# Inverses in 32x32 tiles, and all low parts of the mixer's weights on DVE

## What was changed

- The masks for the merges become 32x32 blocks, repeated down the partitions.
- The inverse and its transpose are kept as the diagonal 32x32 blocks, those of both 128-token tiles and four heads in one array; the merges 2 to 5 are done on these with 32x32 matmuls, and the last merge (32 to 64) takes the block below the diagonal, turned apart.
- ACT, DVE and POOL do one operation for each merge where they did two to six; POOL also writes zeros to the full `u`.
- The sums for the layer norm's mean are made in four strips of 32 columns, each over a quarter of the tiles, with one closing matmul by ones and a copy between them.
- No slot's low part is made by POOL any more (`on_pool` is false everywhere).
- The gates' thread is taken first among ACT's and DVE's threads; one more `yield` stands in them; the last norm of the attention starts in the step in which its heads end; ACT loads the logarithm's table earlier; the addition of half the logarithms needs no product of its own.

```diff
         for g in range(2):
             for part in range(3):
-                product(("w_in", part, g), "w_in_2", part * GW + g * COLS, 2 if g or part else 0)
+                product(("w_in", part, g), "w_in_2", part * GW + g * COLS, 0)
         for b in MOBA_BLOCKS:
-            product(("moba", b), "w_in_2", 4 * GW + 2 * NG + b * COLS, 2)
+            product(("moba", b), "w_in_2", 4 * GW + 2 * NG + b * COLS, 0)
         for g in range(2):
-            product(("w_in", 3, g), "w_in_2", 3 * GW + g * COLS, 2)
+            product(("w_in", 3, g), "w_in_2", 3 * GW + g * COLS, 0)
         for half, b in W_OUT_ORDER:
-            product(("w_out", half, b), "w_out_2", b * COLS, 2, half * GW, GW)
+            product(("w_out", half, b), "w_out_2", b * COLS, 0, half * GW, GW)
...
     def add_to_mean(b):
         bank = k.bank.at("mean")
         pe.wait_ge(*k.dve_done.at("u", b))
-        for t in range(b * PT, (b + 1) * PT):
-            done = pe.matmul(bank[:, 0:T], k.m("ones"), k.u[:, t, :], start=t == 0, stop=t == KT - 1)
...
+        pe.wait_ge(*k.dve_done.at("u", b + 1))
+        for n in range(CT):
+            t, rows = b * PT + n, slice(n * STRIP, (n + 1) * STRIP)
+            done = pe.matmul(bank[rows, 0:T], k.m("ones")[:, 0:STRIP], k.u[:, t, :], start=b == 0, stop=b == D // PAIR - 2)
...
+    def mean():
+        pe.wait_ge(*k.act_done.at("strips of mean"))
+        pe.matmul(k.bank.at("mean")[:, T:2 * T], k.m("ones"), k.mean, start=True, stop=True).then_inc(*k.pe_done.mark("mean"))
+        yield
...
+    in_blocks = [(t, h, r) for t in range(TT) for h in heads for r in BLOCKS]
+    pairs = [(BLOCKS[0], BLOCKS[1]), (BLOCKS[2], BLOCKS[3])]
+    in_pairs = [(t, h, *pair) for t in range(TT) for h in heads for pair in pairs]
...
     for n in LEVELS:
-        for t in range(TT):
-            bank = open_bank("y", g, n, t)
-            pe.wait_ge(*k.pool_done.at("off", g, n, t))
-            pe.wait_ge(*k.dve_done.at("inv", g, n - 1, t))
-            for h, r in in_halves:
-                done = pe.matmul(by_head(bank)[r, h, r], k.off[t][r, h, r], k.decay[t][r, h, r], start=True, stop=True)
-            done.then_inc(*k.pe_done.mark("y", g, n, t))
-        yield
-        for t in range(TT):
...
-            if n < 6:
-                bank = open_bank("inv step", g, n, t)
-                for h, r in in_halves:
-                    done = pe.matmul(by_head(bank)[r, h, r], u[r, h, r], y[r, h, r], start=True, stop=True)
...
-            bank = open_bank("u step", g, n, t)
-            for h, r in in_halves:
-                done = pe.matmul(by_head(bank)[r, h, r], y[r, h, r], u[r, h, r], start=True, stop=True)
...
+        bank = by_block(open_bank("y", g, n))
+        pe.wait_ge(*k.dve_done.at("inv", g, n - 1))
+        if n < 6:
+            pe.wait_ge(*k.pool_done.at("off", g, n))
+            for t, h, r in in_blocks:
+                done = pe.matmul(bank[r, 0, t, h, :], k.off[r, 0, t, h, :], inv_u[r, 0, t, h, :], start=True, stop=True)
+        else:
+            pe.wait_ge(*k.act_done.at("a across", g))
+            for t, h, first, second in in_pairs:
+                done = pe.matmul(bank[second, 0, t, h, :], k.a_blocks[first, 1, t, h, :], inv_u[first, 0, t, h, :], start=True,
+                                 stop=True)
...
+        if n < 6:
+            for t, h, r in in_blocks:
+                pe.matmul(bank[r, 0, t, h, :], inv_u[r, 1, t, h, :], y[r, t, h, :], start=True, stop=True)
+            for t, h, r in in_blocks:
+                done = pe.matmul(bank[r, 1, t, h, :], y[r, t, h, :], inv_u[r, 1, t, h, :], start=True, stop=True)
+        else:
+            for t, h, first, second in in_pairs:
+                done = pe.matmul(bank[first, 1, t, h, :], y[second, t, h, :], k.u_t[t][second, h, second], start=True, stop=True)
...
-def in_turn(heads, depth):
+def in_turn(heads, depth, then=None):
...
-                k.dve_beside.start(dve_gates(k, dve))
+                k.dve_beside.start_first(dve_gates(k, dve))
```

More of the change, by code:

```diff
@@ L51, in rel_buckets @@
     return np.where(distance < max_exact, distance, np.minimum(large, BUCKETS - 1))
-MASKS = ["identity", "ones", "cumsum", "same_chunk", "causal_neg", "merge1"] + [f"merge{n}_t" for n in range(1, 7)]
+BLOCK = 32
+MASKS = ["identity", "ones", "cumsum", "same_chunk", "causal_neg", "blocks_1", "blocks_2", "half_identity"]
+BLOCK_MASKS = ["identity", "merge1"] + [f"merge{n}_t" for n in range(1, 6)]
 BIAS_W = 384
@@ L68, in masks @@
     out["causal_neg"] = np.where(same & (i >= j), 0, NEG).astype(np.float32)
-    for n in range(1, 7):
+    i, j = i[:BLOCK], j[:, :BLOCK]
+    blocks = [i == j]
+    for n in range(1, 6):
         m = ((i >> n) == (j >> n)) & (((i >> (n - 1)) & 1) == 1) & (((j >> (n - 1)) & 1) == 0)
-        if n == 1:
-            out["merge1"] = m.astype(np.float32)
-        out[f"merge{n}_t"] = m.T.astype(np.float32)
+        blocks += [m, m.T] if n == 1 else [m.T]
+    blocks = np.concatenate(blocks + [np.zeros((BLOCK, BLOCK), bool)], axis=1).astype(np.float32)
+    for n in range(2):
+        out[f"blocks_{n + 1}"] = np.tile(blocks[:, n * P:(n + 1) * P], (P // BLOCK, 1))
     return np.stack([out[k] for k in MASKS], axis=1)
@@ L271, in m, with block_mask @@
         return self.mask[:, MASKS.index(name), :]
+    def block_mask(self, name):
+        n = BLOCK_MASKS.index(name)
+        at = n * BLOCK % P
+        return self.m(f"blocks_{n * BLOCK // P + 1}")[:, at:at + BLOCK]
     def buffers(self):
@@ L339, in buffers @@
         flat = lambda n: self.work[:, n].rearrange("p t h n -> p (t h n)")
+        by_block = lambda x: x.rearrange("p (s t h n) -> p s t h n", t=TT, h=CT, n=BLOCK)
+        self.inv_u = by_block(flat(0)[:, 0:CT * P])
+        self.y = by_block(flat(0)[:, CT * P:CT * P + CT * P // 2])
         self.sums_by_row = flat(1)[:, 0:2 * T]
         self.qk_squares = [flat(n).rearrange("p (h t) -> p h t", h=CT) for n in (1, 2)]
-        off = self.sq_buf[0].rearrange("p k t -> p (k t)").rearrange("p (t h n) -> p t h n", t=TT, h=CT)
-        self.off = [off[:, t] for t in range(TT)]
+        off = self.sq_buf[0].rearrange("p k t -> p (k t)")
+        self.a_blocks, self.off = by_block(off[:, 0:CT * P]), by_block(off[:, CT * P:CT * P + CT * P // 2])
         self.kb, self.kd = (by_token(b) for b in self.tmp_buf)
@@ L934, in add_to_mean @@
         pe.wait_ge(*k.dve_done.at("u", b))
-        for t in range(b * PT, (b + 1) * PT):
-            done = pe.matmul(bank[:, 0:T], k.m("ones"), k.u[:, t, :], start=t == 0, stop=t == KT - 1)
-        if b == D // PAIR - 1:
-            done.then_inc(*k.pe_done.mark("mean"))
+        pe.wait_ge(*k.dve_done.at("u", b + 1))
+        for n in range(CT):
+            t, rows = b * PT + n, slice(n * STRIP, (n + 1) * STRIP)
+            done = pe.matmul(bank[rows, 0:T], k.m("ones")[:, 0:STRIP], k.u[:, t, :], start=b == 0, stop=b == D // PAIR - 2)
+        if b == D // PAIR - 2:
+            done.then_inc(*k.pe_done.mark("strips of mean"))
     for b in range(D // PAIR):
@@ L951, in pe_conformer @@
                 pe.wait_ge(*f)
-        if b >= 3:
-            add_to_mean(b - 3)
+        if b in (4, 6):
+            add_to_mean(b - 4)
     def sums_of_layer_norm():
-        yield from idle(2)
+        yield from idle(3)
         bank, free = k.bank.take("variance")
@@ L965, in next_means @@
         yield from idle(4)
-        for b in range(D // PAIR - 3, D // PAIR - 1):
-            add_to_mean(b)
+        add_to_mean(D // PAIR - 4)
         yield
@@ L970, in pe_conformer @@
     pe_plain_product(k, pe, ("keys",), k.mem_scaled, lambda g: [k.act_done.at("scaled", "mem_norm", g)])
-    add_to_mean(D // PAIR - 1)
+    add_to_mean(D // PAIR - 2)
+    def mean():
+        pe.wait_ge(*k.act_done.at("strips of mean"))
+        pe.matmul(k.bank.at("mean")[:, T:2 * T], k.m("ones"), k.mean, start=True, stop=True).then_inc(*k.pe_done.mark("mean"))
+        yield
+    k.pe_beside.start(mean())
     k.pe_beside.start(sums_of_layer_norm())
@@ L1068, in act_conformer @@
         act_hi(k, act, i)
+    act.wait_ge(*k.pe_done.at("strips of mean"))
+    act.activation(k.mean, k.bank.at("mean")[:, 0:T], ACT.Copy).then_inc(*k.act_done.mark("strips of mean"))
     act.wait_ge(*k.pe_done.at("mean"))
-    act.activation(k.mean, k.bank.at("mean")[:, 0:T], ACT.Copy, scale=1.0 / D).then_inc(*k.act_done.mark("mean"))
+    act.activation(k.mean, k.bank.at("mean")[:, T:2 * T], ACT.Copy, scale=1.0 / (STRIP * D)).then_inc(*k.act_done.mark("mean"))
     k.bank.give(("mean",), k.act_done)
@@ L1555 @@
 LEVELS = range(2, 7)
+BLOCKS = [slice(i * BLOCK, (i + 1) * BLOCK) for i in range(P // BLOCK)]
 HALVES = [slice(0, CHUNK), slice(CHUNK, P)]
@@ L1560, in state_of, with by_block, in_all @@
     return k.u_t[0] if c % 2 else k.state
+def by_block(bank):
+    return bank.rearrange("p (s t h n) -> p s t h n", s=2, t=TT, h=CT)
+def in_all(mask, n):
+    return mask.unsqueeze(1).broadcast_to([P, n, BLOCK])
 def half_of(c):
@@ L1610, in pe_delta @@
```

(112 more changed lines are left out.)

22 lines of the change are left out of this document (11 added, 11 removed).

## The computation

```python
def conformer_conv(h, w_in, b_in, dw, dw_b, ln_g, ln_b, w_out, b_out):
    ...
    u = causal_dwconv(u, dw) + dw_b
    u = jax.nn.silu(layernorm(u, ln_g, ln_b))   # mean over 2048 features
    return u @ w_out + b_out

def gated_delta_rule(q, k, v, g, beta):         # chunks of C = 64 tokens, 8 heads
    ...
    A = jnp.where(tri_strict, jnp.einsum('bhnid,bhnjd->bhnij', kb, k) * decay, 0.0)
    T = lax.linalg.triangular_solve(eye + A, jnp.broadcast_to(eye, A.shape), left_side=True, lower=True)
    u = jnp.einsum('bhnij,bhnjd->bhnid', T, v * beta[..., None])
    w = jnp.einsum('bhnij,bhnjd->bhnid', T, kb * jnp.exp(G)[..., None])
    ...

def hybrid_mixer(x, norm_g, w_in, ...):
    proj = h @ w_in                             # 2048 x 7184
    qkv_a = jax.nn.silu(causal_dwconv_2(qkv_a, gdn_conv_w))
    o_a = gated_delta_rule(...)
    o_b = moba_attention(...)
    return o @ w_out
```

## The kernel as it stood

| what | before |
|---|---|
| median of the runs | 2437.91 us |
| the profiled execution, its span | 2435.58 us, 2433.9 us |
| PE busy | 2403.1 us (99%) |
| DVE busy | 1660.3 us (68%) |
| ACT busy | 1129.2 us (46%) |
| POOL busy | 254.0 us (10%) |
| `w_lo` on DVE (L498), whole span | 640 x 1249 ns |
| taps of the first block (L1142), 128x256 | 480 x 476 ns |
| 1113 to 1200 us: PE, DVE busy | 80.41, 64.33 of 87 us |
| 1200 to 1300 us: PE, DVE busy | 99.34, 74.11 of 100 us |
| 1300 to 1400 us: PE, DVE busy | 95.82, 60.92 of 100 us |
| 1400 to 1500 us: PE, DVE busy | 100.00, 43.78 of 100 us |
| 1500 to 1620 us: PE, DVE busy | 116.63, 52.07 of 120 us |
| 1620 to 1700 us: PE, DVE busy | 78.39, 61.75 of 80 us |

### Profiler output for the unedited kernel

One profiled execution on the slowest core, in us unless ns is written; L12 is line 12 of the kernel. 1 busy time (PEld: TensorE's weight loads), 2 busy tenths in 40 slices (PEclk: granted clock), 3 DMA queues, 4 the chain that ended last, 5 costly groups with the idle time before them and its releaser, 6 DMA issues.

```text
span 2433.9 us, 37736 instructions
## 1 busy us (share of the span) xinstructions
PE 2403.1 (99%) x15408; PEld 2139.0 (88%) x15408; DVE 1660.3 (68%) x2284; ACT 1129.2 (46%) x1517; POOL 254.0 (10%) x125
## 2 busy tenths in 40 slices
PE   9999999999999999999999999999999999999998
PEld 8888799888888888889997998998888888888886
DVE  5998756666666666678776544368776767667677
ACT  4000445544544544564636456556443444444444
POOL 0000000000000000002442533430000101000000
PEclk9999999999999999999999999999999999999999
DMA  7446456666666656555444455455666666666663
GB/s 251 152 143 208 141 184 190 191 189 192 190 190 191 190 182 197 190 184 150 139 114 122 123 156 156 156 186 159 192 187 193 186 193 186 193 188 192 189 191 129
DMA packets 379754, 428.10 MB, mean 176 GB/s; under 512 B 16536, under 2 KB 328128, under 8 KB 379584
## 3 DMA queue, kind: packets, MB, share of 16 engines
q1 hardware_dynamic: 374464, 421.58, 56.0%
q10 hardware_dynamic: 5120, 4.12, 0.6%
HBM read 423.54 MB, written 3.67 MB: 176 GB/s over the span
## 4 chain that ended last, share of the span: by engine, by line
PE 93%; DVE 3%; ACT 2%; issue 1%; DMA 1%; SPq 0%; ACTq 0%; DVEq 0%
PE product L590 39%; PE product L592 20%; PE product L539 19%; PE product L564 10%; PE product L561 1%; ACT w_hi L491 1%; DMA w_raw<-in_cc_w_in 1%; DVE w_lo L498 0%; DVE x_residual L647 0%; PE small L1634 0%; PE small L1648 0%; DVE heads L2325 0%; ACT h_operand L813 0%; DVE scratch L723 0%; PE small L1644 0%
## 5 line engine op out<-in xcount | busy, mean ns | idle before, releaser
L491 ACT ACTIVATE w_hi<-w_raw 128x1024 fp32r<-128x1024 f32 x708 | 747.5, 1058 | 816.6 <-PE product L592 574.7
L498 DVE TENSOR_TENSOR w_lo<-w_raw,w_hi 128x1024 fp32r<-128x1024 f32 x640 | 798.0, 1249 | 480.9 <-ACT w_hi L491 480.4
L590 PE MATMUL product<-h_operand,w_hi 128*128 128x512 f32 x2496 | 867.6, 393 | 1.1 <-DVE x_residual L794 1.1
L592 PE MATMUL product<-h_operand,w_lo 128*128 128x256 f32 x2496 | 694.9, 278 | 0.0
L590 PEld LDWEIGHTS product<-h_operand,w_hi 128*128 128x128 f32 x2496 | 467.5, 187 | 107.3 <-DVE x_residual L794 1.4
L592 PEld LDWEIGHTS product<-h_operand,w_lo 128*128 128x128 f32 x2496 | 470.1, 188 | 0.1
L590 PE MATMUL product<-mlp_hidden,w_hi 128*128 128x512 f32 x1024 | 355.3, 394 | 0.0
L506 POOL TENSOR_TENSOR w_lo<-w_raw,w_hi 128x1024 fp32r<-128x1024 f32 x68 | 172.1, 2531 | 1399.2 <-ACT w_hi L491 1399.2
L592 PE MATMUL product<-mlp_hidden,w_lo 128*128 128x256 f32 x1024 | 283.6, 277 | 0.0
L590 PE MATMUL product<-mid_operand,w_hi 128*128 128x512 f32 x704 | 244.3, 390 | 0.0
L539 PE MATMUL product<-h_operand,w_hi 128*128 128x256 f32 x1280 | 240.7, 289 | 0.3 <-DVE w_lo L498 0.3
(11 more groups left out here) (320 smaller groups left out, 2492.8 us busy)
## 6 DMA issues: line engine op xcount, KB each, us to landing
w_raw<-in_mlp_w SPq DMA_DIRECT2D x256, 512.0 KB, 3.7
w_raw<-in_w_in SPq DMA_DIRECT2D x112, 512.0 KB, 3.8
w_raw<-in_w_gate SPq DMA_DIRECT2D x88, 512.0 KB, 3.6
w_raw<-in_w_up SPq DMA_DIRECT2D x88, 512.0 KB, 4.0
w_raw<-in_w_down SPq DMA_DIRECT2D x88, 512.0 KB, 3.4
w_raw<-in_cc_w_in SPq DMA_DIRECT2D x128, 256.0 KB, 2.9
w_raw<-in_w_out SPq DMA_DIRECT2D x32, 512.0 KB, 4.1
w_raw<-in_cc_w_out SPq DMA_DIRECT2D x28, 512.0 KB, 4.6
```

The source lines that it names most:

```text
L491: act.activation(k.w_hi[i % SPLIT], raw_of(k, i), ACT.Copy).then_inc(*k.act_done.mark("w_hi", i))
L498: dve.tensor_tensor(k.w_lo[i % SPLIT], raw_of(k, i), k.w_hi[i % SPLIT].bitcast(F32), ALU.subtract).then_inc(*k.dve_done.mark("w_lo", i))
L590: pe.matmul(out, hi[:, kk, n], x.both[:, kt].rearrange("p a t -> p (a t)"), start=s == 0 and kk == 0, stop=False, skip_group_check=True)
L592: done = pe.matmul(out[:, 0:T], lo[:, kk, n], x.hi[:, kt, :], start=False, stop=last and kk == WIDE_K - 1, skip_group_check=True)
```

## Measured

Run time stayed within half a per cent, down by 0.29%.

| | before | after |
|---|---|---|
| median | 2436.36 us (2434.12 to 2449.68, 20 runs) | 2429.65 us (2422.42 to 2441.06, 20 runs) |
| ratio, 95% interval | | 0.9971 (0.996 to 0.9981) |
| span of the profiled execution | 2433.9 us | 2427.0 us |
| PE, DVE, POOL busy | 2403.1, 1660.3, 254.0 us | 2395.6, 1658.4, 59.5 us |
| 1113 to 1160 us of the span: PE busy | 43.53 of 47 us | 47.00 of 47 us |

The account below looks back on a forecast made before the run. TensorE was taken to bound the kernel, busy 2403.1 of 2433.9 us. Gains of 5 (inverses), 5 (mean) and 4 us (waits) summed to 14, giving 2424 us, range 2406 to 2441.

Parts of the forecast that it names:

- the class within 0.5%: Whole kernel: the case that its time stays within 0.5% of the kernel before; chance 0.38.
- The inverses: TensorE's small products in the mixer: 1856 records at 17 ns, some 31 us against 34.8 plus 2; gain about 5 us.
- The route to the slower side: Inverses on TensorE: small tiles don't overlap further, 29 ns a record, 54 us in all; kernel 2450 us; slower had 0.12.
- The mean in strips: Layer norm's mean on TensorE: 2.3 us plus half a microsecond for the closing matmul, against 8.0; gain 5 us.
- The low parts on DVE: POOL's 68 low parts: 85 us more DVE work, mostly paid by lost delays; 4 us fewer waits, shared with the gates.
- The gates first: Mixer's gates taken first: together with the low parts on DVE, a gain of 4 us in waits.

## Review

### Why the prediction was right in direction and too large

The prediction was 2424 us, 12 to 14 less than before, with 0.5 on a gain of over 0.5%; measured were 2429.65 us, 6.7 less (0.29%), inside its range of 2406 to 2441 but in the class within 0.5%, which had 0.38. The main cause of the measured outcome is TensorE's shorter work for the inverses, 11.4 us; the rest of the change gave 3.1 us, and 8.0 us were lost again because it moved a buffer to a place where TensorE's matmuls on it are slower. With the buffer 64 bytes higher the kernel was 14.5 us faster than before. That this is the forecast's 14 us is luck: the inverses gave twice their 5 us, all else a third of its 9. These differences of medians are uncertain by 3 to 5 us each.

- **The inverses: mechanism right, size too small.** The prediction held that four 32x32 tiles on different rows run side by side and put a record at 17 ns instead of 39, for a gain of 5 us. The merges took 21.7 us of TensorE where they had taken 34.8, and with the transposes 24.6 us where they had taken 37.2, which is 13.3 ns a record. With all of the change but the inverses the kernel took 2433.14 us, and with them and the buffer 64 bytes higher 2421.69: 11.4 us. The Trainium skill, page "TensorE: Matmul & The Clock Gate", section "Part 3: Packing small matmuls — row/col tiling", states that loads and matmuls on tiles of different row groups overlap; the trace agrees: a matmul's record lasts 195 ns, and with four tiles in turn the merges' records fill 12.3 ns each, against 39 with two larger tiles. The route to the slower side, tiles that overlap no further at 29 ns a record, did not come.
- **The mean in strips: about right.** TensorE's time for it went from 8.0 to 3.2 us, as forecast (5 us). The lead in the first block was 3.8 us in the changed kernel's trace, and 0.8 to 4.0 in four other kernels with the same code there. In the three with 0.8 to 1.6 the convolution's output product, which the change doesn't touch, ran at 120.0 ns a matmul instead of 117.0, which is 2.3 us; without that all lie between 3.1 and 4.0.
- **The low parts on DVE: right that the load doesn't matter, wrong that waits would shrink.** The prediction expected 4 us less of waits, from this and from the gates being taken first. The taps went from 766 to 478 ns and DVE's busy time stayed the same (1660.3 and 1658.4 us) with 68 more low parts, as the prediction argued. The Trainium skill, page "SBUF — State Buffer", section "SBUF: two separate sides", calls the port pair that DVE and GpSimd share an exclusive lock, held for a whole instruction; the trace agrees: a mask product of DVE took 2.90 us from 1210.86 us on, while POOL made a low part from 1210.37 to 1213.21, and the same product takes 0.68 us at its shortest. (The 0.69 us that the prediction set beside it are of another operation.) But the prediction read DVE by its load and not by its order. Every low part waits for ACT's high part, which waits for TensorE to finish a slot, and DVE's small work stands behind it; with POOL taking every second slot there was slack, without it TensorE waited 6.6 us in the attention (3.1 before), and its granted clock stood at 1.2 GHz there for 7 us (3 before). Put into the kernel before alone, the move to DVE measured a ratio of 0.9999 (0.9988 to 1.001): about 4 us gained at the gates, 1.6 of them by the clock, and about 4 lost from the attention on. Undone in the changed kernel it measured 2430.78 us against 2429.65, no difference that can be told either.
- **The gates first: right, not separated.** The idle time of TensorE from 1113 to 1160 us went from 3.5 us to none, and the stage gained 7.0 us in every kernel with the new order, with or without POOL. In part this is the clock, which the prediction didn't count: before, it fell to 1.2 GHz at 1155.1 us, after the waits, and the kernel before with nothing but a buffer moved gained 1.6 us there, as its clock didn't fall. The move to DVE alone gains 4.3 there. All parts but the inverses together, which had 9 us in the forecast, took 3.1 us off the kernel, ratio 0.999 (0.9976 to 1.0005).
- **The step that failed: a sum without the layout.** The prediction took every matmul outside the changed lines to cost what it had cost. Four masks and one small buffer fewer moved `mid_operand` from byte 194208 of a partition to 192096, and every second 512-column matmul on it then took 240 ns to the next instead of 228. Moving it up by 64 bytes, so that it lies 2048 below its old place, gave 2421.69 us, 8.0 less; moving it in the kernel before to 196192, 4096 above the new place, gave 2443.78, 7.6 more. Of these 8 us the traces place 4.5 in the down products and 1.4 in the mixer's output product. In three of the four kernels with the new place 1.7 us more were lost in one product between the down products whose own operand had not moved; why is open.

### What to carry to other kernels

When TensorE is 99% busy, count the time of its own small products first: here cutting them to 32x32 tiles on different rows doubled their number and still saved a third of their time. Before judging a change by its total, compare the same untouched instructions in both traces: if they got slower, look at what moved in memory, and pad the buffers back to their old places. Read the granted clock of each stage beside its waits before you put a difference of 1 or 2 us down to the code. Giving an idle engine's work to a busier one is to be judged by what then stands behind which wait in that engine's order, not by its load.

### What the runs showed of the hardware

- The place of a moving operand in a partition matters to TensorE's rate, in steps as small as 64 bytes. With `mid_operand` (k-tiles 2048 bytes apart) at byte 192096 or 196192, 512-column matmuls took 240 and 229 ns in turn; at 194208 or 192160 nearly all took 228 to 229. No engine waited, the granted clock stayed at its upper level (2.4 GHz) through the down products in both, and the number repeated to the nanosecond in four traces against four. The place of the operand isn't all: in three of the four kernels with the new place one product on `h_operand`, which had not moved, ran at 176.7 ns a matmul instead of 173.3. Which property of the address decides (192096 and 196192 are 96 above a multiple of 128, the others 32) wasn't tried further, nor whether the weights' place takes part.
- Records of 32x32 matmuls of float32 start 9 to 10 ns apart on average within a block when four row tiles take turns, and 16 ns apart where only two are in play, as in the last merge; 64x64 matmuls with two row tiles started 28 to 29 ns apart. With the end of each block (a record lasts 195 ns) this is 12.3 ns of busy time a record for blocks of 64 and 22 for the last merge's blocks of 32.
- The same waits can cost different time at the lower clock: with the same 6.6 us of waits in the attention, TensorE spent 7 us at 1.2 GHz there in the changed kernel (3.7 us lost in the stage) and 3 in the one with the norm a step later (2.3 us lost).
- The same code can run at two rates from one execution to the next: the convolution's output product stood at 117.0 ns a matmul in some traces and 120.0 in others with the same layout, and in one trace the MLP stood at 176.7 instead of 173.3 throughout, which made that execution 12 us longer. What decides this wasn't found.
